# RWKV token operands kept in DRAM by operand and head half, in runs of 1 KB

## The chip, the cores and the metric

The kernel runs on one NeuronCore of a Trainium2 chip, in float32 throughout. The metric is the device time of one execution in microseconds (us). Five engines take their instructions in order, each from its own queue, and wait for each other through semaphores: TensorE (PE in the profile; PEld is its weight load), VectorE (DVE), ScalarE (ACT), GpSimd (POOL) and SyncE (SP). SyncE computes nothing and issues most of the transfers between DRAM and the on-chip memory (SBUF); 16 DMA engines carry them out.

## The reference, cut to what matters

One layer of a backbone over 2048 latent tokens and 256 context tokens, width 1024. The token-mixing half projects the tokens, runs two groups of recurrent heads in both directions (HGRN2 and RWKV-7), and projects back; the other half is a mixture of experts. The change lies in the RWKV-7 group, 8 heads of 64. Per head and direction it keeps a 64 x 64 state and, token by token, computes

```
def step(s, inp):
    rt, wt, kt, vt, kkt, at = inp
    sa = jnp.einsum('nbhij,nbhj->nbhi', s, kkt)
    s = (s * wt[..., None, :] - sa[..., :, None] * (kkt * at)[..., None, :]
         + vt[..., :, None] * kt[..., None, :])
    return s, jnp.einsum('nbhij,nbhj->nbhi', s, rt)
```

and the readout normalises the sum of both directions and adds `sum(r * k * r_k) * v` to it, before a gate:

```
yn = ((y - mu) * lax.rsqrt(var + RW_GN_EPS)).reshape(y.shape[:-2] + (D_RW,)) * gn_w + gn_b
bonus = jnp.sum(r * k * r_k, -1, keepdims=True) * v
return (yn + bonus.reshape(bonus.shape[:-2] + (D_RW,))) * g
```

## The kernel before

The program is a list of stages with a barrier between them: `modulation`, `rw_projection`, `hg_projection_and_prep`, `masks`, `scans`, `readout`, `experts`, `combine`. They hand data on through tensors in DRAM (`scratch`, L2538). The one that the change is about is `rw_tm` (L2555): for both directions and 36 steps of 64 tokens it holds three token operands, beta, kappa and v, as rows of 512 values per token. A row's 512 values are 4 pairs of heads (`NPAIR`), in each pair 2 heads ("halves"), in each head 64 values.

**Prep** (`RwkvPrep`, L887; in the stage `hg_projection_and_prep`). It works on 128 tokens (two steps) at a time, 18 half rounds in all. TensorE transposes v, beta and kappa into PSUM banks (L1093, L1103); ScalarE copies each bank to SBUF (`act`: v at L1027 into `vt`, beta and kappa at L1054 into `tm`); SyncE stores them (`store`: v at L958, four stores, for two steps in two directions; beta and kappa at L972, two stores per direction). Each store moves the 64 partitions of one step. ScalarE writes `vt` and `tm` again one half round later, behind a wait for the stores. The HGRN2 projection runs beside it in the same stage.

**Scans** (`RwkvScan`, L1307, beside `HgrnScan`). A step takes the 64 tokens of both directions in chunked form: two gram products (`gram`, L1422; the first needs the step's loads, L1413), a mask on VectorE (L1560), an inverse built up in levels (`cross` L1443, `grow` L1451 and L1454, with ScalarE at L1504, VectorE at L1575 and GpSimd at L1544 in between), while the chain of the step before (`rhs`, `solve`, `out`, `state`) is done in the same round. The order on TensorE is the list `RW_ORDER` (L1299), with the direction alternating; the tasks of the HGRN2 scan, which has steps of 128 tokens, are merged into it by given times (`both_scans`, L1603). So each HGRN2 step goes with two RWKV steps, and its output products (L450 to L459) come at the end of every second RWKV step. The head halves sit on the two halves of the partitions: h = 0 on 0 to 63, h = 1 on 64 to 127.

The loads are SyncE's (`sync`, L1337): for step n and each direction one load of the operands `rw_in` (L1343) and one of the tokens for each half (L1345), all three counted by one semaphore. There are two buffers; the loads of step n wait until the state of step n-2 is written (L1341). Behind the loads of every first step of a pair come those of the HGRN2 scan (L353, L354).

```
tok = S["rw_tm"][d, bass.ds(n, 1)].rearrange("n s x (j h e) -> h s (n x) j e", h=2, e=RW_C)
for h in range(2):
    sp.dma_start(self.tm[u][d][h * RW_C:(h + 1) * RW_C], tok[h]).then_inc(got, 16)
```

So a token load takes for each of 64 tokens (s) and 3 operands (x) four pieces of 64 values, 256 B each, that lie 512 B apart in DRAM.

**Readout** (`Readout`, L1657). For tiles of 128 tokens SyncE loads the scan outputs and v (L1732), two tiles ahead. ScalarE scales v by head (`v_scale`, L1804, eight instructions, L1808), VectorE adds the bias to it in place (`variance`, L1850), normalises y and adds that sum to it (`rw_gate`, L1860).

Of the kernel before, what the change touches and what calls it, by code (L numbers as in the profile page):

```python
# [26 lines left out]
ALU = mybir.AluOpType  # L27
# [3 lines left out]
P = 128  # L31
# [716 lines left out]
class HgProjection:  # L748
# [112 lines left out]
    def pe(self, pe, g, b):  # L861
        nc, s, NO = self.nc, self.s, self.NO
        for o, (kind, j, c0) in enumerate(HG_OUTS):
# [5 lines left out]
            for k in range(KD):  # L869
# [7 lines left out]


PREP_USES = [("decay0", 0, "act"), ("decay1", 1, "act"), ("a", 2, "act"), ("gate", 3, "act"), ("norm", 0, "dve"), ("v", 1, "act"),
             ("beta0", 2, "act"), ("kappa0", 3, "act"), ("beta1", 0, "act"), ("kappa1", 1, "act"), ("bonus", 2, "dve")]  # L880
# [6 lines left out]
class RwkvPrep:  # L887
# [60 lines left out]
    def store(self, sp, q, ahead):  # L948
# [7 lines left out]
        for c in range(2):  # L956
            for d in range(2):
                sp.dma_start(S["rw_tm"][d, bass.ds(self.step_of(q, d, c), 1), :, 2, :].rearrange("n s e -> s (n e)"),  # L958
                             self.vt[c * RW_C:(c + 1) * RW_C, :]).then_inc(s["v_stored"], 16)
        if ahead:  # L960
# [7 lines left out]
        for d in range(2):  # L968
            sp.wait_ge(s["act_emptied"], ACT_USES * q + 5 + 2 * d + 2)
            sp.sem_inc(turns, 1)  # L970
            for c in range(2):
                sp.dma_start(S["rw_tm"][d, bass.ds(self.step_of(q, d, c), 1), :, 0:2, :].rearrange("n s x e -> s (n x) e"),  # L972
                             self.tm[d][c * RW_C:(c + 1) * RW_C]).then_inc(s[f"tm_stored{d}"], 16)
        sp.wait_ge(s["b_ready"], q + 1)
# [22 lines left out]
    def act(self, act, q, b):  # L997
# [28 lines left out]
        wait(act, s["v_stored"], 64 * q)  # L1026
        nc.scalar.activation(self.vt[:], self.ps[1][:], ACT.Copy).then_inc(s["act_emptied"], 1)  # L1027
        yield 0.31
# [11 lines left out]
        for d in range(2):  # L1040
            yield 0.57 + 0.14 * d
            act.wait_ge(s["w_ready"], 2 * q + d + 1)
            wait(act, s[f"w_stored{d}"], 32 * q)
            for x, src in enumerate((self.bt[d], self.pi[d])):
                row = self.w[d][:, :, HEAD + x * XW:HEAD + (x + 1) * XW].rearrange("p c (j t) -> p j c t", t=RW_C)
                ins = nc.scalar.activation(row, src[:].rearrange("p j (c t) -> p j c t", t=RW_C), ACT.Copy)
            ins.then_inc(s["row_ready"], 1)
            yield 0.62 + 0.14 * d
            for i in range(2):
                use = 6 + 2 * d + i  # L1050
                filled(use)
                if i == 0:
                    wait(act, s[f"tm_stored{d}"], 32 * q)
                nc.scalar.activation(self.tm[d][:, i, :], self.ps[PREP_USES[use][1]][:], ACT.Copy).then_inc(s["act_emptied"], 1)  # L1054

# [251 lines left out]
class RwkvScan:  # L1307
# [29 lines left out]
    def sync(self, sp, n, u):  # L1337
        S = self.S
        for d in range(2):
            s, got = self.s[d], self.loaded[u][d]  # L1340
            wait(sp, s["s_ready"], n - 1)  # L1341
            tok = S["rw_tm"][d, bass.ds(n, 1)].rearrange("n s x (j h e) -> h s (n x) j e", h=2, e=RW_C)
            sp.dma_start(self.row[u][d][:], S["rw_in"][d, bass.ds(n, 1)].rearrange("n p x -> p (n x)")).then_inc(got, 16)  # L1343
            for h in range(2):
                sp.dma_start(self.tm[u][d][h * RW_C:(h + 1) * RW_C], tok[h]).then_inc(got, 16)  # L1345

# [310 lines left out]
class Readout:  # L1657
# [4 lines left out]
    def __init__(self, nc, m, A, S, K):  # L1662
# [8 lines left out]
        self.y = [[sb(f"rw_y{u}{d}", [P, 2, NPAIR, RW_C]) for d in range(2)] for u in range(2)]  # L1671
        self.hg, self.rg, self.v, self.bo = two("hg_g", [P, D_HG]), two("rw_g", [P, D_RW]), two("v", [P, D_RW]), two("bonus", [P, RH])
        self.yn, self.sq, self.sq2 = sb("y_sum", [P, D_RW]), sb("squares", [P, D_HG]), sb("squares_rw", [P, D_RW])
        self.hs, self.hr, self.heps = sb("hg_mean_sq", [P, HH]), sb("hg_rstd", [P, HH]), sb("hg_eps", [P, HH])
# [44 lines left out]
    def load(self, sp, i, u):  # L1719
# [7 lines left out]
        for cc in range(2):  # L1727
            q = slice(cc * RW_C, (cc + 1) * RW_C)
            for d, n in ((0, 2 * i + (4 + cc)), (1, (RW_STEPS - 1 - cc) - 2 * i)):
                sp.dma_start(self.y[u][d][q].rearrange("t h j e -> t h (j e)"),  # L1730
                             S["rw_y"][d, bass.ds(n, 1)].rearrange("n (h t) j e -> t (n h) (j e)", h=2)).then_inc(c, 16)
            sp.dma_start(self.v[u][q], S["rw_tm"][0, bass.ds(2 * i + (4 + cc), 1), :, 2, :].rearrange("n s e -> s (n e)")).then_inc(c, 16)  # L1732
        sp.dma_start(self.hg[u][:], S["hg_g"][bass.ds(i * P + CTX, P), :]).then_inc(c, 16)
# [70 lines left out]
    def v_scale(self, act, i, u):  # L1804
        act.wait_ge(self.s[f"loaded{u}"], self.got(i, u))
        for h in range(RH):
            q = slice(h * RW_C, (h + 1) * RW_C)
            ins = self.nc.scalar.activation(self.v[u][:, q], self.v[u][:, q], ACT.Copy, scale=self.bo[u][:, h:h + 1])  # L1808
# [36 lines left out]
    def variance(self, dve, i, u):  # L1845
# [3 lines left out]
        dve.wait_ge(s["v_scaled"], i + 1)  # L1849
        o.link(V.tensor_tensor(self.v[u][:], self.v[u][:], self.half["gn_b"][:], ALU.add))  # L1850
        dve.wait_ge(s["y_squared"], i + 1)
        V.tensor_reduce(self.yv[:], self.sq2[:].rearrange("p (h e) -> p h e", h=RH), AX.X, ALU.add).then_inc(s["var_ready"], 1)

    def rw_gate(self, dve, i, u):
# [4 lines left out]
        o.link(V.tensor_tensor(yn[:], yn[:], self.half["gn_w"][:], ALU.mult))  # L1859
        o.link(V.tensor_tensor(yn[:], yn[:], self.v[u][:], ALU.add))  # L1860
        wait(dve, s["mix_turned"], i)
# [676 lines left out]
def scratch(nc, kind=None):  # L2538
# [3 lines left out]
    def t(name, shape, dt=F32):  # L2542
# [11 lines left out]
        "rw_in": t("rw_in", (2, RW_STEPS, P, ROW)),  # L2554
        "rw_tm": t("rw_tm", (2, RW_STEPS, RW_C, 3, D_RW)),  # L2555
        "rw_y": t("rw_y", (2, RW_STEPS, P, NPAIR, RW_C)),
# [77 lines left out]
```

## Time and profile before

| what | us |
|---|---|
| median of three timed runs | 5299.23 |
| lowest and highest of them | 5294.71, 5325.04 |
| profiled execution, its own time | 5331.71 |
| its span, first to last instruction | 5329.8 |
| projection of HGRN2 and prep | from 640 to 1512 |
| scans | from 1536 to 3236 |
| readout | from 3236 to 3620 |
| experts and combine | from 3620 to the end |

The profiled execution is 32 us longer than the median of the timed runs. Times in the rows are counted from the start of its span. TensorE's busy time covers 82% of the span, ScalarE's 23%, VectorE's 42%, GpSimd's 28%; the granted clock of TensorE is 0.913 of full speed in the mean. Idle time of an engine costs something only where the next work of the chain waits for it.

### The profile page before, as it was taken

Reading aid. Unit: us, or ns where it says so; the run is one execution under the profiler, and the core shown is the slowest. Engines: PE = TensorE matmul, PEld = TensorE weight load, DVE = VectorE, ACT = ScalarE, POOL = GpSimd, SP = SyncE. Lnnn points to the kernel's source line nnn. Section 1 sums busy time; section 2 is a strip of 40 time slices with the busy share of each in tenths; the row PEclk is TensorE's granted clock in tenths of the full one; section 3 lists DMA queues with packets and bytes.
Section 4 is the critical chain, followed back from the end, with each engine's and each line's share of the span. In section 5 each row is a group of like instructions: output and inputs, shape, how many; then the busy total and the mean of one; then the engine's idle time right before and its main releaser. Section 6 shows DMA issues by size and latency. Waiting matters only on the chain. (4 is left out here: it accounts for less than half of the span.)

```text
span 5329.8 us, 123036 instructions
## 1 busy us (share of the span) xinstructions
PE 4381.7 (82%) x47298; PEld 2984.8 (56%) x47298; DVE 2250.0 (42%) x4072; ACT 1214.9 (23%) x3101; POOL 1510.6 (28%) x1933
## 2 busy tenths in 40 slices
PE   3998799899969888988888885875699999999950
PEld 1877666666658777877777773443233333333320
DVE  1112176666644544544445444887111111111138
ACT  0001044443433333333333332321000000000000
POOL 0000011011125544545445453443222212222210
PEclk7999899999989999999999997987899999999975
DMA  9312255555533232232322325432757798887864
GB/s 302 126 58 71 67 184 194 163 179 187 167 94 90 70 82 62 70 90 70 88 60 68 89 70 149 141 132 82 291 228 283 323 370 365 363 364 325 340 242 185
DMA packets 365510, 917.20 MB, mean 172 GB/s; under 512 B 181121, under 2 KB 220417, under 8 KB 332065
## 3 DMA queue, kind: packets, MB, share of 16 engines
q1 hardware_dynamic: 310208, 760.24, 41.2%
q0 software_dynamic: 47392, 133.02, 7.1%
q10 hardware_dynamic: 7488, 17.83, 0.9%
q8 instruction: 326, 5.34, 0.4%
q14 instruction: 96, 0.78, 0.0%
HBM read 951.35 MB, written 211.26 MB: 218 GB/s over the span
## 5 line engine op out<-in xcount | busy, mean ns | idle before, releaser
L2405 PE MATMUL exp_gate_up<-exp_w_gate,exp_rows_and_rowsT 128*64 128x512 f32 x1664 | 773.2, 624 | 89.9 <-DMA exp_w_up<-in_moe_w_up_dram 89.0
L2405 PE MATMUL exp_gate_up<-exp_w_up,exp_rows_and_rowsT 128*64 128x512 f32 x1664 | 773.9, 624 | 0.0
L2405 PEld LDWEIGHTS exp_gate_up<-exp_w_gate,exp_rows_and_rowsT 128*64 128x64 f32 x1664 | 235.9, 144 | 592.7 <-issue 592.7
L1544 POOL TENSOR_TENSOR rw_A_level<-rw_A_rho_beta,const_level_masks 128x256 f32<-128x256 f32 x432 | 336.7, 795 | 705.4 <-DVE rw_A_rho_beta L1560 428.8
L721 PE MATMUL rwp_product<-rwp_hT,rwp_w_rw 128*128 128x256 f32 (+1 forms) x2016 | 443.9, 383 | 0.0
L874 PE MATMUL hgp_product<-hgp_hT,const_w_hg 128*128 128x256 f32 x1728 | 410.4, 394 | 26.6 <-DMA hgp_hT<-s_hT 15.8
L2359 DVE TENSOR_TENSOR exp_hidden<-exp_hidden,exp_gate_up 64x512 f32<-64x512 f32 x104 | 71.9, 692 | 821.9 <-ACT exp_hidden L2340 821.9
L721 PEld LDWEIGHTS rwp_product<-rwp_hT,rwp_w_rw 128*128 128x128 f32 (+1 forms) x2016 | 380.9, 189 | 61.2
L874 PEld LDWEIGHTS hgp_product<-hgp_hT,const_w_hg 128*128 128x128 f32 x1728 | 337.6, 199 | 87.8 <-DMA hgp_hT<-s_hT 16.3
L2429 PE MATMUL exp_down<-exp_w_down,exp_hiddenT 128*64 128x512 f32 x1664 | 380.0, 598 | 1.1
L1575 DVE TENSOR_TENSOR rw_inverse<-rw_inverse,rw_inverse_bank 128x512 f32<-128x512 f32 x288 | 196.5, 685 | 356.8 <-PE rw_inverse_bank L1454 354.8
L2340 ACT ACTIVATE exp_hidden<-exp_gate_up 64x512 f32<-64x512 f32 x104 | 61.2, 588 | 1075.1 <-PE exp_gate_up L2405 1075.1
L2313 POOL DMA_INDIRECT s_yb<-exp_out,exp_row_slot x104 | 104.2, 1002 | 677.2 <-PE exp_rows_turned L2391 552.2
L1451 PE MATMUL rw_inverse_bank<-rw_inverse,rw_X 64*64 64x64 f32 x5760 | 246.2, 227 | 60.3 <-ACT rw_X L1504 40.2
L1443 PE MATMUL rw_inverse_bank<-rw_inverse,rw_A_level 64*64 64x64 f32 x5760 | 231.9, 222 | 45.8 <-DVE rw_inverse L1575 37.3
L1451 PEld LDWEIGHTS rw_inverse_bank<-rw_inverse,rw_X 64*64 64x64 f32 x5760 | 211.1, 140 | 74.2 <-issue 68.0
L411 POOL TENSOR_TENSOR hg_scaled_qk<-hg_qkf,hg_exponent 128x256 f32<-128x256 f32 x252 | 217.3, 862 | 121.7 <-ACT hg_exponent L380 121.4
L871 PE MATMUL hgp_product<-const_w_hg,hgp_hT 128*128 128x512 f32 x576 | 251.6, 592 | 0.0
L2009 PE MATMUL read_projected<-read_w_out,read_mixT 128*128 128x512 f32 x512 | 235.9, 621 | 4.1 <-DVE read_w_out L1874 2.9
L1504 ACT ACTIVATE rw_X<-rw_inverse_bank 128x256 f32<-128x256 f32 x360 | 135.2, 380 | 452.9 <-PE rw_inverse_bank L1443 447.3
L1443 PEld LDWEIGHTS rw_inverse_bank<-rw_inverse,rw_A_level 64*64 64x64 f32 x5760 | 199.0, 135 | 67.2 <-issue 58.9
L2405 PEld LDWEIGHTS exp_gate_up<-exp_w_up,exp_rows_and_rowsT 128*64 128x64 f32 x1664 | 235.8, 144 | 0.0
(385 smaller groups left out, 7942.8 us busy)
## 6 DMA issues: line engine op xcount, KB each, us to landing
exp_w_gate<-in_moe_w_gate_dram SPq DMA_DIRECT2D x104, 2048.0 KB
exp_w_up<-in_moe_w_up_dram SPq DMA_DIRECT2D x104, 2048.0 KB
exp_w_down<-in_moe_w_down_dram SPq DMA_DIRECT2D x104, 2048.0 KB
s_rw_in<-prep_operands SPq DMA_DIRECT2D x72, 514.0 KB, 4.1
rw_operands<-s_rw_in SPq DMA_DIRECT2D x72, 514.0 KB, 5.5
rw_tokens<-s_rw_tm SPq DMA_DIRECT2D x144, 192.0 KB, 6.6
hg_qkf<-s_hg_in SPq DMA_DIRECT2D x36, 768.0 KB, 7.9
mod_w<-in_w_mod_dram SPq DMA_DIRECT2D x24, 1024.0 KB, 26.1
```

Of the source, the lines that this page charges most:

```text
L411: nc.gpsimd.tensor_tensor(zk, level_views(k, d, l)[1], dk, ALU.mult)
L721: mm = nc.tensor.matmul(mp[o % 2][0:width, 0:GROUP], w_in[:, k, c0 - 5 * D_HG:c0 - 5 * D_HG + width], hT[b][:, k, :], start=(k == 0), stop ...
L871: mm = nc.tensor.matmul(self.mp[o % 4][:], self.hT[b][:, k, j * P:(j + 1) * P], self.w[:, k, c0:c0 + D_HG], start=(k == 0), stop=(k == KD ...
L874: mm = nc.tensor.matmul(self.mp[o % 4][:, 0:GROUP], self.w[:, k, c0:c0 + P], self.hT[b][:, k, :], start=(k == 0), stop=(k == KD - 1))
L1443: i = nc.tensor.matmul(self.pa[d][q, 0, j, :], self.al[d][l % 2][q, j, :], self.rt[u][d][q, 1, j, :], start=True, stop=True)
L1451: i = nc.tensor.matmul(self.pa[d][q, 0, j, :], self.x[d][q, j, :], self.rt[u][d][q, 0, j, :], start=True, stop=True)
L1504: nc.scalar.activation(self.x[d][:], self.pa[d][:, 0], ACT.Copy).then_inc(s["x_ready"], 1)
L1544: nc.gpsimd.tensor_tensor(self.al[d][l % 2][:], self.ar[u][d][:, :, 0, :], self.K["lvc"][:, d, l, :].unsqueeze(1).broadcast_to([P, NPAIR, ...
L1575: V.tensor_tensor(rt[:], rt[:], self.pa[d][:], ALU.add).then_inc(s["r_ready"], 1)
L2009: mm = self.nc.tensor.matmul(self.py[j][:], self.mT[:, k, :], self.w_out[:, k, j * 512:(j + 1) * 512], start=(k == 0), stop=(k == KD - 1))
L2405: i = nc.tensor.matmul(pgu[u][q:q + BLK], xT[:, k, r * BLK:(r + 1) * BLK], w[r][:, k, :], start=(k == 0), stop=(k == KD - 1))
L2429: i = nc.tensor.matmul(pd[u][c * 64 + x:c * 64 + x + BLK], hT[u][:, k, x:x + BLK], wd[r][:, k, c * 512:(c + 1) * 512], start=(k == 0), sto ...
```

## The change

`rw_tm` in DRAM is now ordered by operand, head half, token and then the 4 x 64 values of that half, so that the values of one token, operand and half are 256 consecutive floats, 1 KB. What writes and reads it follows:

- Two helpers, `by_pair` and `by_half`, view a row of 512 in the order pair, half, element, where the row is stored by pair and by half.
- In prep ScalarE's copies out of PSUM (v, beta, kappa) write the row by half; the same 512 values, in other places. SyncE's stores take two (v) or four (beta and kappa) runs of 1 KB per partition, where they took one of 2 KB or of 4 KB.
- In the scans a token load takes 3 runs of 1 KB per partition, where it took 12 of 256 B. What lies in SBUF there is as before.
- In the readout v is loaded in two runs of 1 KB per partition and lies by half; ScalarE scales the heads at their new places, and VectorE's sum with the bias writes a new tile `v_bias`, by pair.

On every engine the program has the same instructions in the same order as before.

```
+def by_pair(t):
+    return t.rearrange("p (j h e) -> p j h e", j=NPAIR, h=2)
+def by_half(t):
+    return t.rearrange("p (h j e) -> p j h e", j=NPAIR, h=2)
...
-                sp.dma_start(S["rw_tm"][d, bass.ds(self.step_of(q, d, c), 1), :, 2, :].rearrange("n s e -> s (n e)"),
-                             self.vt[c * RW_C:(c + 1) * RW_C, :]).then_inc(s["v_stored"], 16)
+                sp.dma_start(S["rw_tm"][d, bass.ds(self.step_of(q, d, c), 1), 2].rearrange("n h s e -> s (n h) e"),
+                             self.vt[c * RW_C:(c + 1) * RW_C].rearrange("s (h e) -> s h e", h=2)).then_inc(s["v_stored"], 16)
...
-                sp.dma_start(S["rw_tm"][d, bass.ds(self.step_of(q, d, c), 1), :, 0:2, :].rearrange("n s x e -> s (n x) e"),
-                             self.tm[d][c * RW_C:(c + 1) * RW_C]).then_inc(s[f"tm_stored{d}"], 16)
+                sp.dma_start(S["rw_tm"][d, bass.ds(self.step_of(q, d, c), 1), 0:2].rearrange("n x h s e -> s (n x h) e"),
+                             self.tm[d][c * RW_C:(c + 1) * RW_C].rearrange("s x (h e) -> s (x h) e", h=2)).then_inc(s[f"tm_stored{d}"], 16)
...
-        nc.scalar.activation(self.vt[:], self.ps[1][:], ACT.Copy).then_inc(s["act_emptied"], 1)
+        nc.scalar.activation(by_half(self.vt[:]), by_pair(self.ps[1][:]), ACT.Copy).then_inc(s["act_emptied"], 1)
...
-                nc.scalar.activation(self.tm[d][:, i, :], self.ps[PREP_USES[use][1]][:], ACT.Copy).then_inc(s["act_emptied"], 1)
+                nc.scalar.activation(by_half(self.tm[d][:, i, :]), by_pair(self.ps[PREP_USES[use][1]][:]), ACT.Copy).then_inc(s["act_emptied"], 1)
...
-            tok = S["rw_tm"][d, bass.ds(n, 1)].rearrange("n s x (j h e) -> h s (n x) j e", h=2, e=RW_C)
+            tok = S["rw_tm"][d, bass.ds(n, 1)].rearrange("n x h s e -> h s (n x) e")
-                sp.dma_start(self.tm[u][d][h * RW_C:(h + 1) * RW_C], tok[h]).then_inc(got, 16)
+                sp.dma_start(self.tm[u][d][h * RW_C:(h + 1) * RW_C].rearrange("s x j e -> s x (j e)"), tok[h]).then_inc(got, 16)
...
+        self.vb = sb("v_bias", [P, D_RW])
...
-            sp.dma_start(self.v[u][q], S["rw_tm"][0, bass.ds(2 * i + (4 + cc), 1), :, 2, :].rearrange("n s e -> s (n e)")).then_inc(c, 16)
+            sp.dma_start(self.v[u][q].rearrange("s (h e) -> s h e", h=2),
+                         S["rw_tm"][0, bass.ds(2 * i + (4 + cc), 1), 2].rearrange("n h s e -> s (n h) e")).then_inc(c, 16)
...
-            q = slice(h * RW_C, (h + 1) * RW_C)
+            at = (h % 2) * NPAIR + h // 2
+            q = slice(at * RW_C, (at + 1) * RW_C)
...
-        o.link(V.tensor_tensor(self.v[u][:], self.v[u][:], self.half["gn_b"][:], ALU.add))
+        o.link(V.tensor_tensor(by_pair(self.vb[:]), by_half(self.v[u][:]), by_pair(self.half["gn_b"][:]), ALU.add))
...
-        o.link(V.tensor_tensor(yn[:], yn[:], self.v[u][:], ALU.add))
+        o.link(V.tensor_tensor(yn[:], yn[:], self.vb[:], ALU.add))
...
-        "rw_tm": t("rw_tm", (2, RW_STEPS, RW_C, 3, D_RW)),
+        "rw_tm": t("rw_tm", (2, RW_STEPS, 3, 2, RW_C, NPAIR * RW_C)),
```

## Rows read from the trace of the kernel before

**Rows 1.** Busy time by window: us, busy us (instructions) per engine, PE clock, DMA share, GB/s
```profile
640.00:1512.00 872.00, 783.72 (x3312) 560.49 (x3312) 559.30 (x792) 359.68 (x793) 87.60 (x162) 0.96 0.54 175
1536.00:3236.00 1700.00, 1484.84 (x34679) 1318.43 (x34681) 823.04 (x1461) 578.29 (x1512) 870.65 (x1080) 0.95 0.29 75
```
**Rows 2.** Waits, 1600 to 3240 us: who, for whom, us, times, longest us
```profile
PE rw_inverse_bank L1422 <- DMA rw_tokens<-s_rw_tm: 35.2, 19, 2.8
PE hg_score_psum L429 <- issue: 20.2, 22, 2.7
PE rw_inverse_bank L1451 <- issue: 16.0, 13, 2.8
...
POOL rw_A_level L1544 <- DVE rw_A_rho_beta L1560: 396.7, 47, 28.4
```
**Rows 3.** SyncE's waits in the scans, and its timeline: start us, us, what
```profile
SPq L1343 <- DVE rw_state L1585: 1363.8, 34, 57.5
...
1944.46 0.33 SPq L1343 DMA_DIRECT2D rw_operands<-s_rw_in  x1
...
1947.12 1.28 SPq L1345 DMA_DIRECT2D rw_tokens<-s_rw_tm  x2
...
1984.73 0.34 SPq L1343 DMA_DIRECT2D rw_operands<-s_rw_in  x1
```
**Rows 4.** TensorE's timeline at first grams: start us, us, what [idle before]
```profile
1547.73 5.38 PE L1422 MATMUL rw_inverse_bank<-rw_operands 64*64 64x128 f32 x48 [2.38 <-DMA rw_tokens<-s_rw_tm]
...
1953.25 1.09 PE L1422 MATMUL rw_inverse_bank<-rw_operands 64*64 64x128 f32 x16
...
1956.19 1.09 PE L1422 MATMUL rw_inverse_bank<-rw_operands 64*64 64x128 f32 x16 [1.85 <-DMA rw_tokens<-s_rw_tm]
...
2013.10 1.96 PE L1422 MATMUL rw_inverse_bank<-rw_operands 64*64 64x128 f32 x32
```
**Rows 5.** DMA packets from 1944 to 1958 us, and the window of the burst
```profile
DMA packets 3522, 2.13 MB, mean 152 GB/s; under 512 B 3200, under 2 KB 3200, under 8 KB 3520
...
1946.00:1956.00 10.00, 7.14 (x180) 6.21 (x176) 5.82 (x10) 3.77 (x10) 5.33 (x7) 1.00 0.92 204
```
**Rows 6.** Packets from 1988 to 1989 us; windows of token loads, 1 KB loads, v stores
```profile
DMA packets 910, 0.23 MB, mean 229 GB/s; under 512 B 910, under 2 KB 910, under 8 KB 910
...
1988.00:1989.00 1.00, 1.00 (x36) 0.93 (x34) 1.00 (x2) 0.00 (x0) 1.00 (x3) 1.00 1.26 229
...
766.00:767.00 1.00, 1.00 (x6) 0.90 (x5) 0.76 (x2) 0.38 (x1) 0.00 (x0) 1.00 1.07 380
...
1380.00:1382.00 2.00, 2.00 (x6) 0.95 (x5) 1.87 (x3) 0.58 (x1) 0.00 (x0) 1.00 0.92 236
```
**Rows 7.** Windows at half clock (PE clock is third from the end); TensorE's timeline
```profile
1673.00:1676.00 3.00, 2.69 (x34) 2.69 (x36) 0.67 (x2) 0.00 (x0) 0.66 (x1) 0.50 0.02 5
...
3178.50:3181.50 3.00, 3.00 (x50) 2.77 (x47) 2.23 (x4) 0.38 (x1) 2.22 (x3) 0.50 0.02 5
1895.00:1908.00 13.00, 12.95 (x60) 8.42 (x60) 1.97 (x6) 0.60 (x1) 0.00 (x0) 0.50 0.44 156
...
2653.00:2672.00 19.00, 19.00 (x83) 11.81 (x81) 1.60 (x6) 1.20 (x2) 0.00 (x0) 0.50 0.27 99
...
2461.75 1.40 PE L429 MATMUL hg_score_psum<-hg_scaled_qk 128*64 128x64 f32 x11 [2.14 <-issue]
```
**Rows 8.** Groups by line and form: xcount, busy us, mean ns of one
```profile
L1054 ACT ACTIVATE prep_tokens<-prep_bank 128x512 f32<-128x512 f32 x68 | 37.6, 592 | 20.7 <-PE prep_bank L1103 20.1
...
L1046 ACT ACTIVATE prep_operands<-prep_decay 128x512 f32<-128x512 f32 x34 | 21.5, 632 | 49.9 <-DVEq L1200 49.9
...
L1839 DVE TENSOR_TENSOR read_y_sum<-read_rw_y 128x512 f32<-128x512 f32 x15 | 11.1, 739 | 9.5 <-DMA read_bonus<-s_rw_bonus 9.5
...
L1850 DVE TENSOR_TENSOR read_v<-read_v,read_gn_b 128x512 f32<-128x512 f32 x15 | 10.4, 691 | 10.6 <-ACT read_v L1808 10.6
```
**Rows 9.** DMA issues: count, KB each, median us to landing
```profile
s_rw_tm<-prep_tokens SPq DMA_DIRECT2D x72, 256.0 KB, 7.1
```

## The prediction

> **What bounds the kernel now.** I read the stages by window first [rows 1]. The change touches three of them: the projection and prep stage (640 to 1512 us), the scans (1536 to 3236 us) and the readout after it. The experts and the combine stage, from 3620 us on, don't touch the tokens. The scans are the longest: 1700 us, in which TensorE is busy for 1485 us while the DMA engines are busy for 0.29 of the time. So bandwidth as an average bounds nothing there, and the next view is what TensorE waits for in that stage [rows 2]. The largest wait for a transfer is the one of the first gram product (L1422): 35.2 us in 19 waits, for the load of the tokens. Two more rows are waits in which nothing in the program is late ("issue"): 20.2 us at L429 and 16.0 us at L1451.
>
> The third view is the queue of SyncE [rows 3]. Its loads for step n wait until the state of step n-2 is written (1363.8 us of waiting in 34 waits: they go out the moment the buffers are free), and then come in one burst: operands, two token loads, operands, two token loads. The fourth is TensorE's order of time behind such a burst [rows 4]. The step of the pair that starts behind the HGRN2 output products has 28 us from its first load (1984.73) to its first gram (2013.10), and waits for nothing. The other step has 9 us: direction 0 starts at 1953.25, and direction 1, loaded last, at 1956.19, after an idle 1.85 us. There are 17 steps of this second kind in the stretch of [rows 2], so one loses 35.2 / 17 = 2.07 us.
>
> Is that wait on the path? TensorE takes its instructions in order, so the score products of the other scan stand behind the waiting gram; VectorE masks its result; GpSimd waits 396.7 us for that mask [rows 2]. The next loads go out when this step's state is done. Everything in the step starts from the grams, so I count what the wait loses as won in full.
>
> **The change part by part.** No instruction is added, removed or reordered on any engine; shapes and addresses change.
>
> (a) The token loads of the scans. Before, a load is 64 partitions x 12 runs of 256 B, 768 packets; now 64 x 3 runs of 1 KB, 192 packets. A step has four such loads: 786 KB, 3072 packets before, 768 after. The burst [rows 5] has 3522 packets and 2.13 MB, of which 3200 are under 512 B, and keeps the engines busy at 0.92 for 10 us. How much sooner does it land? The trace has no token load in 1 KB runs, so I bound it. In a microsecond with 256 B packets alone, 910 of them moved at 229 GB/s with a busy share of 1.26 [rows 6], so a packet takes 1.26 x 16 us / 910 = 22 ns. In a microsecond of 1 KB packets (the loads of prep's raw columns, 128 partitions) it is 380 GB/s at 1.07, 371 packets of 46 ns [rows 6].
> By rate: 786 KB at 229 GB/s is 3.4 us, at 380 it is 2.1 us; 1.4 us sooner. By engine time: 3072 x 22 / 16 = 4.25 us against 768 x 46 / 16 = 2.2 us; 2.0 us sooner. The low end is the nearest row with 64 partitions, the stores of v in 2 KB runs at 236 GB/s [rows 6]: 3.3 us, nothing won. The high end: at 204 GB/s the burst moves 2.04 MB in 10 us; if the 1.25 MB that aren't tokens took their 3.3 us at 380 GB/s, tokens cost 6.7 us now and 2.1 then, 4.6 us sooner, and all of the wait is gone. I take 1.7 us, between the two middle values, which is below the 2.07 us lost: 17 x 1.7 = 29 us. Ends: 2 and 35 us. If more than the wait goes, the next thing late is TensorE itself, which reaches the second gram at 1954.34.
>
> The Trainium skill (DMA: Bandwidth & Descriptors, "Why small descriptors are slow") gives a fixed overhead of about 3 cycles per packet, 11 cycles for 256 B. By that a 1 KB run costs 35 cycles instead of 44, a fifth less. The rows above show more than that, 46 ns against 4 x 22 ns. By the page the tokens would land 0.2 x 3.4 = 0.7 us sooner; that result is the first rival below.
>
> (b) At the start of the scans the two directions' first grams wait for the same loads, the second 2.38 us behind the first [rows 4]. Two directions of 1.7 us: 3 us.
>
> (c) The granted clock. Seven of those waits are followed by about 3 us (once 6) at the lower level, 1.2 GHz, before it is 2.4 GHz again; the first and the last stand in [rows 7]. 24 us at half clock cost 12 us if TensorE alone counts, nothing if the chain through the other engines does. I take 5.
>
> (d) The waits with no releaser. Some 36 us at L429 and L1451 [rows 2]. The one at 2461.75 [rows 7] is in the burst of a step of the other kind: TensorE breaks off in the middle of 16 products, with nothing late, and runs the next 13 us at 1.2 GHz. I read it as instructions that come late, through the same DMA engines. Four such stretches of 12 to 19 us stand in the scans, the first and the last in [rows 7], 57 us in all, worth up to 28 us. A burst that is 1.7 us shorter of 10 leaves less to collide with; bounds are all of it (64 us won) and as much lost, if the longer packets hold an instruction packet up. Nothing in the rows decides; I take a sixth of the 36 waited, 5 us, and nothing for the long stretches.
>
> (e) Prep. 90 copies from PSUM (72 of prep_tokens, 18 of v) write pairs permuted. Flat from PSUM takes 592 ns, the permuted copy of the operands 632 [rows 8]: 90 x 0.04 = 4 us on ScalarE, which is busy 360 of 872 us [rows 1]; hidden by that idle time, 4 us if not. The token stores go from 4 KB runs to four of 1 KB, those of v from 2 KB to two. A store lands after 7.1 us [rows 9], and its buffer is next written a half round later, 872 / 18 = 48 us. Bounds on landing are half of 7.1 us (1 KB runs at 380 GB/s) and double; it costs 0 either way, since the rest of the half round hides it, and 7 us once, at the stage's end, if that cover is gone.
>
> (f) Readout. The loads of v have twice the packets, and are issued two tiles ahead: 0. The sum of v and the bias reads and writes by pair and half: the sum of y in that form takes 739 ns, this one 691 [rows 8]: 16 x 0.05 = 1 us, on VectorE, which sets this stage: -1 us. The scale of v (L1808) takes other columns, the same number.
>
> Sum: 29 + 3 + 5 + 5 - 1 = 41 us. The profiled execution took 5331.7 us (span 5329.8): 5291. The median of the three timed runs is 32 us lower, so I take the same 41 us from it: 5299.2 - 41 = 5258 us.
>
> **The rivals.**
> 1. The tokens hardly land sooner: 64 partitions bound the rate (236 GB/s against 229), or the overhead per packet is small. For it: the store row. Against: packet times of 22 and 46 ns. At 0.7 us: 12 + 1 + 2 + 2 - 1 = 16 us, 5283. A load that stays as it was (the run split again on its way) belongs here too, at 5299.
> 2. The bursts were worse than their token waits: with them shorter, half of (d) goes as well, and all of (a) and (c). 35 + 3 + 12 + 18 + 14 = 82 us: 5217. For it: the longest idle times without a releaser, 2.7 and 2.8 us [rows 2], are longer than the token wait itself. Against: the HGRN2 loads follow at once and keep the engines busy anyway.
> 3. Slower: an instruction packet meets the longer packets at every step behind which the HGRN2 products stand, not at 4 of 17. TensorE then idles 2 us more and runs 13 us at 1.2 GHz, as at 1895 [rows 7]: 8.5 us for each of 13 more, 111 us, less the 41: 5369. It decides from five such steps on. For it: at 2461.75 the clock fell behind such an idle time [rows 7]. Against: these loads make the engines busy for less time, not more.
>
> **How the numbers follow.** The forecast has 0.50, with a range of its own from 5230 to 5285; rival 1 has 0.27 (0.20 at 5283, 0.07 at 5299), rival 2 0.15, rival 3 0.08. A measurement here tells about 1%, 53 us, from no change, so faster means below 5246. Faster: all of rival 2 and 0.18 of the forecast, 0.33. Slower: rival 3 and a little for the spread of the runs, 0.09. Same: 0.58. The range runs from the middle of rival 2 to above the unchanged time: 5205 to 5300.
>
> **What would show it.** Right: DMA packets under 512 B in the scans fall by the 36 x 3072 = 110,592 of the token loads; rw_tokens lands nearly 2 us sooner in the median; the wait of L1422 for tokens falls from 35.2 us below 10; the scans take about 1660 us; prep and readout stay within 3 us. Wrong: the token wait is unchanged or has become one for rw_operands of the same size; or it is gone and the stage is no shorter, because the "issue" rows or the stretches at 1.2 GHz have grown by as much.

## The result, and the profile after

The changed kernel takes 5269.1 us (median of 8, 5252.6 to 5281.4) against 5297.0 us before (8, 5291.8 to 5325.0): a ratio of 0.9938, 95% interval 0.9916 to 0.9960. That is 28 us by the medians and 33 by the ratio, 0.5 to 0.6%, less than the 1% that the prediction counts as a difference. The forecast was 5258 us, 41 us less than before.

The two profiled executions are 73 us apart (5331.7 and 5258.5 us), more than twice the difference of the medians; the one of before is longer than all eight of its timed executions. So this pair of profiles overstates the change, and each kernel was profiled a second time (below). First the rows that answer to those of before. The view by window, prep and the scans; columns as in [rows 1]:

```profile
638.00:1510.00 872.00, 784.07 (x3312) 560.71 (x3312) 558.96 (x792) 359.57 (x793) 87.49 (x162) 0.96 0.55 175
1534.00:3176.00 1642.00, 1449.66 (x34695) 1293.61 (x34697) 826.90 (x1462) 578.54 (x1512) 871.80 (x1080) 0.97 0.26 78
```

Prep is as long as it was, with the same busy time on every engine. The scans took 1642 us, 58 less than in [rows 1], with the same instructions; TensorE's busy time fell by 35 us, its granted clock went from 0.95 to 0.97. As no instruction was removed, I take the busy time that went for time at 1.2 GHz: by the clock's records there are 82 us less of that in the scans, and TensorE's busy time would fall by half of them, 41 us.

The waits from 1600 to 3180 us, which answer to [rows 2] (lines of the scans are 10 further down):

```profile
POOL rw_A_level L1554 <- DVE rw_A_rho_beta L1570: 356.6, 44, 24.4
...
PE rw_inverse_bank L1432 <- DMA rw_tokens<-s_rw_tm: 28.1, 18, 2.5
...
PE hg_score_psum L429 <- issue: 15.4, 19, 3.0
PE rw_inverse_bank L1461 <- issue: 10.6, 11, 3.1
```

The wait for tokens is still there: 28.1 us in 18, after 35.2 in 19. The two waits with no releaser went from 36.2 to 26.0 us.

The DMA issues of the whole run, and all its packets:

```profile
DMA packets 303045, 917.20 MB, mean 174 GB/s; under 512 B 70528, under 2 KB 169216, under 8 KB 269600
...
rw_tokens<-s_rw_tm SPq DMA_DIRECT2D x144, 192.0 KB, 5.8
s_rw_tm<-prep_tokens SPq DMA_DIRECT2D x72, 256.0 KB, 7.3
```

and the same view of before:

```profile
DMA packets 365510, 917.20 MB, mean 172 GB/s; under 512 B 181121, under 2 KB 220417, under 8 KB 332065
...
rw_tokens<-s_rw_tm SPq DMA_DIRECT2D x144, 192.0 KB, 6.6
```

The change does what it says: before, 181,121 packets were under 512 B, so 110,593 have gone, the 36 x 3072 of the token loads and one. But a token load lands after 5.8 us in the median where it took 6.6. That is 0.8 us sooner; I had counted on 1.7, and named nearly 2 as the sign of being right.

One step behind its burst, SyncE and TensorE in the view by time (the pair to [rows 4]):

```profile
2374.53 0.33 SPq L1353 DMA_DIRECT2D rw_operands<-s_rw_in  x1
...
2377.26 1.40 SPq L1355 DMA_DIRECT2D rw_tokens<-s_rw_tm  x2
...
2382.11 1.09 PE L1432 MATMUL rw_inverse_bank<-rw_operands 64*64 64x128 f32 x16
...
2385.24 1.09 PE L1432 MATMUL rw_inverse_bank<-rw_operands 64*64 64x128 f32 x16 [2.04 <-DMA rw_tokens<-s_rw_tm]
```

From the first load to direction 1's gram it is 10.7 us here. Over the 17 steps of this kind the median went from 11.4 to 10.7 us, 0.7 sooner (0.8 in the second pair of profiles). Direction 0's gram came sooner too, by 0.3 us in the mean of either pair, so the distance of the two grams, and with it the wait, shrank by some 0.45 us only.

Prep's copies and the sum of v and bias, by line and form (the second from the readout alone), to [rows 8]:

```profile
L1064 ACT ACTIVATE prep_tokens<-prep_bank 128x512 f32<-128x512 f32 x72 | 39.7, 592 | 21.4 <-PE prep_bank L1113 20.7
...
L1863 DVE TENSOR_TENSOR read_v_bias<-read_v,read_gn_b 128x512 f32<-128x512 f32 x16 | 11.0, 690 | 7.9 <-ACT read_v L1821 7.9
```

Permuting cost neither engine anything: 592 ns and 690 ns, as before.

### The profile page after: what moved, and what is told of

The parts are those of the page before. It is cut to its first block and busy times, and to the rows that moved or that the text cites. A ratio compares the mean times of both kernels' runs of the same rounds, so it can differ in the third digit from the quotient of the medians.

```text
span 5256.6 us, 123036 instructions
## 1 busy us (share of the span) xinstructions
PE 4345.0 (83%) x47298; PEld 2960.0 (56%) x47298; DVE 2252.9 (43%) x4072; ACT 1214.9 (23%) x3101; POOL 1512.4 (29%) x1933
```

## The experiments

Three numbers are read from each profile of the scans, from 60 us after their start: the idle time of TensorE (idle times over 0.4 us) for tokens, its idle time with no releaser (in brackets the part that falls in a burst, the DMA engines busy for over 0.6 of the idle time and the microsecond ahead), and the time at 1.2 GHz, summed from the clock's records. The expectations use earlier forms of the sum that comes out: with 1552 us and a half, then with 1534 us and 0.4. Over all 14 profiles it is

scans = 1535 us + 1.04 x (token and no-releaser waits) + 0.39 x (time at 1.2 GHz),

and no profile is off by more than 6.6 us, while the scans go from 1590 to 1702 us. It is a fit of three numbers to 14 profiles: it says what the time goes with, and measures no cause by itself. Ratios are to the kernel before, executed side by side. A profile is one execution and can lie off its kernel's median: the one of two128 is its shortest (5217.9 us, median 5246.5), the one of three128 among its longer ones (5230.3, median 5217.0).

```
kernel          ratio (95% interval)      tokens  no releaser  1.2 GHz  scans, us
before          1                          34.7   61.1 (31.6)   160     1701.9
before, again                              34.1   48.6 (22.9)   113     1666.9
changed         0.9938 (0.9916, 0.9960)    28.1   47.9 (22.2)    85     1643.5
changed, again                             25.8   47.7 (22.5)   109     1654.5
late_before     0.9960 (0.9939, 0.9981)     0     63.4 (35.6)   116     1646.3
the same, again                             0     64.8 (37.2)    99     1644.3
late_after      0.9914 (0.9883, 0.9945)     0     65.4 (33.7)   106     1645.3
one128          0.9975 (0.9953, 0.9996)     6.4   80.0 (54.2)   150     1676.6
two128          0.9909 (0.9876, 0.9942)     4.0   45.9 (21.0)    55     1604.7
three128        0.9857 (0.9814, 0.9899)    16.7   34.9 (8.3)     61     1613.7
third           0.9821 (0.9790, 0.9853)     1.3   34.2 (6.1)     41     1589.6
bytoken         0.9942 (0.9919, 0.9965)    26.3   56.0 (28.3)   106     1661.5
late_two128     0.9914 (0.9880, 0.9947)     0     63.0 (31.4)   126     1646.9
late_spread     0.9951 (0.9932, 0.9969)     0     74.4 (26.6)    96     1649.7
```

Of the idle time with no releaser, the part outside the bursts is 25 to 32 us in 13 of the 14 profiles, whatever the loads (48 in late_spread); what the experiments move is the part inside.

**What the wait with no releaser is.** The trace answers this without a new kernel. It lists a DMA queue of the kind "instruction" with packets of 16 KB; in the changed kernel there are 273 of them between 1600 and 3120 us, one for every 246 matmuls and weight loads of TensorE in the mean (30 instructions of all other engines). There 45 idle times without a releaser lie between 1600 and 3120 us, and each one ends 1.1 to 2.0 us after such a packet has landed; so do all 52 of before and all 56 of one128. Of the 97 other idle times of the changed kernel 5 do. One of them in one128, TensorE by time:

```profile
2904.46 0.69 PE L429 MATMUL hg_score_psum<-hg_scaled_qk 128*64 128x64 f32 x16
...
2908.24 1.98 PE L1460 MATMUL rw_inverse_bank<-rw_inverse,rw_X 64*64 64x64 f32 x32 [3.09 <-issue]
```

and the DMA queues from 2905 to 2907 us (packets, MB, share of 16 engines):

```profile
q1 hardware_dynamic: 452, 0.69, 95.5%
q0 software_dynamic: 20, 0.07, 8.5%
q8 instruction: 1, 0.02, 3.0%
```

Queue q1 carries the loads and fills the engines. The one instruction packet started at 2905.8 us, 0.6 us into the idle time, and took 0.97 us, no more than such packets do elsewhere (1.04 us in the mean of that run). So it wasn't slow on its way; it started late. The Trainium skill (Runtime: NRT & Kernel Launch, "Instruction fetch mechanics") says that a 16 KiB block is fetched while the one before it runs and that crossing to it is mostly hidden. The trace agrees by count, 45 idle times on 273 packets in the changed kernel, but these cost TensorE 48 us there, and up to 80 us in the others (one128).

**Take the token wait away: late_after and late_before.** The grams read the operands alone; the tokens are first read by the right-hand sides, a step later. Both directions' operands go out first, the tokens have a semaphore of their own:

```diff
+            wait(sp, self.s[d]["s_ready"], n - 1)
+            sp.dma_start(self.row[u][d][:], S["rw_in"][d, bass.ds(n, 1)].rearrange("n p x -> p (n x)")).then_inc(self.loaded[u][d], 16)
+        for d in range(2):
+            got = self.tokens_in[u][d]
...
+            pe.wait_ge(self.tokens_in[w][d], 16 * (n - 1 - w) + 32)
```

> The changed kernel, with the first grams waiting for the operands alone (a semaphore of its own for the tokens, awaited by the right-hand sides one step later, and both directions' operands loaded ahead of the tokens). Theory W (the wait of the second direction's gram for its tokens is on the path): the 28 us that are left of it in the changed kernel's scans go, 2 to 3 us more at their start, 5269 - 30 = 5239 us. Rival R (something else is as late, so the wait only changes its name): 5260 to 5269 us, and the first gram then waits for its operands or the sum of idle times in the scans stays.

> The kernel before, its 256 B runs kept, with the same edit as the run late_after. Theory W (what the 1 KB runs win is the token wait and no more): with no token wait in either, this kernel and late_after agree within 5 us, both near 5240 us. Rival C (the 1 KB runs win mostly by shorter bursts, in which instructions come late and after which TensorE stands at 1.2 GHz): this kernel is 15 to 25 us slower than late_after, and the idle times without a releaser and the time at 1.2 GHz are longer here.

Measured: late_after 5251.6 us (5231.8 to 5280.1), late_before 5280.1 us (5254.5 to 5302.6). The waits of TensorE from 1600 to 3130 us in late_after:

```profile
PE hg_score_psum L429 <- issue: 30.5, 31, 2.8
...
PE rw_inverse_bank L1464 <- issue: 10.7, 9, 2.1
```

and from 1600 to 3120 us in late_before:

```profile
PE hg_score_psum L429 <- issue: 35.6, 35, 2.7
...
PE rw_inverse_bank L1454 <- issue: 6.0, 7, 1.3
```

The token wait is gone from both. All of it (35 us) is worth about 21 us to the kernel before, the 28 us left in the changed kernel about 13 (5297 x the difference of the ratios). So the wait is on the path of the kernel before, as theory W says; the 13 us are not clear of noise, as the two intervals overlap. About half of the wait is given back: in late_after the row of L429 has doubled. The edit also sends both directions' operands closer together (0.87 us apart in the median, 2.10 in the changed kernel), and no run parts that from moving the wait. Theory W's other forecast, that the two kernels agree within 5 us, fell: with no token wait in either they are 28 us apart by the medians and 24 by the ratios, where the change itself gains 28 and 33. So most of the change's gain is not the token wait, as rival C says. Its 15 to 25 us hold by the ratios; the longer idle times and the longer time at 1.2 GHz that it names don't show in the profiles:

> The run late_before once more, for a second profile: its first was of an execution of 5260 us, its median is 5280. Theory C (without any token wait, 256 B runs cost by late instructions and at 1.2 GHz): a typical execution has more of these two than late_after (34 us in bursts, 106 us at 1.2 GHz) by together some 20 us of time. Rival: equal, and the difference of the medians lies elsewhere, outside the scans.

Measured: 5256.7 us, again an execution much shorter than the kernel's median, and again as long in the scans as late_after. Theory C speaks of a typical execution, and neither profile is one. What stands is the clock of the timed executions: 0.9163 in the mean for late_before, 0.9189 for late_after, which is 2 x 0.0026 x 5270 = 27 us less at 1.2 GHz, worth 0.39 x 27 = 11 us. The rest of the 28 (or 24) is not explained.

**The same two kernels once more.**

> The kernel before once more, for a second profile: the one on which the prediction rests was of its longest execution (5332 us, median 5297). Theory: the token wait is there in every execution alike (33 to 37 us), what differs from one to the next is instructions that come late in bursts and the time at 1.2 GHz, so this profile has less of these two than the first (32 and 160 us), and scans = 1534 + (token and late-instruction waits) + 0.4 x (time at 1.2 GHz) holds within 8 us. Rival: the token wait itself varies by 10 us or more.

> The changed kernel once more, for a second profile. Token wait 26 to 30 us as in the first; where its time is nearer to the median (5269) than the first profile's 5259, the time at 1.2 GHz is above 85 us. The second profiles of the two kernels then differ by about 28 us, with 7 us of it in the token wait and the rest in late instructions and at 1.2 GHz.

Measured: 5280.8 and 5272.0 us, single executions. The waits from 1600 to 3180 us, before:

```profile
PE rw_inverse_bank L1422 <- DMA rw_tokens<-s_rw_tm: 34.9, 19, 3.5
...
PE rw_inverse_bank L1451 <- issue: 16.8, 15, 2.8
PE hg_score_psum L429 <- issue: 11.7, 17, 1.5
```

and changed:

```profile
PE rw_inverse_bank L1432 <- DMA rw_tokens<-s_rw_tm: 25.8, 17, 2.6
PE hg_score_psum L429 <- issue: 14.3, 18, 2.4
PE rw_inverse_bank L1461 <- issue: 14.2, 14, 1.7
```

The token wait is the one thing that comes out alike in both pairs: 6.6 and 8.3 us less. The rest varies between executions of one kernel: 48 us at 1.2 GHz between the two of before, 24 between the two of the changed kernel, and 9 us of no-releaser time in bursts between the two of before. This second pair is only 9 us apart, not the 28 I expected, and 8.3 of these are the token wait.

**How the tokens are loaded: one128, two128, three128.** The layout stays. Instead of one load per head half over 64 partitions, one, two or three loads over all 128, split by operand (two128 shown):

```diff
-            tok = S["rw_tm"][d, bass.ds(n, 1)].rearrange("n x h s e -> h s (n x) e")
+            tok = S["rw_tm"][d, bass.ds(n, 1)].rearrange("n x h s e -> (h s) (n x) e")
-            for h in range(2):
+            for lo, hi in ((0, 2), (2, 3)):
```

> The changed kernel with both head halves of a direction's tokens in one load over 128 partitions instead of two over 64 (1 KB runs as before; two DMA issues fewer per step). Theory P (64 partitions bound the rate: a microsecond of token packets moved 258 GB/s in the changed kernel, one of prep's 128 partitions 380): 786 KB land in 2.1 instead of 3.0 us, 1 us sooner, and theory I (the row of issues on SyncE, 0.65 us each, sets the end) 1.3 us sooner; either way 17 x 1 to 1.3 = 17 to 22 us off, 5247 to 5252 us, and the wait of the first gram for tokens falls from 28 to about 10 us. Rival B (the bytes of the whole burst bound it): 5265 to 5269 us, wait unchanged.

> The changed kernel with two loads of tokens per direction as before, but each over all 128 partitions (operands 0 and 1 in one, operand 2 in the other), runs of 1 KB: the number of issues is that of the changed kernel, the partitions are those of the run one128. Theory P (partitions): as good as one128, 5247 to 5252 us, and the mean of a 1 KB packet falls from about 65 to 46 ns. Theory I (issues) and rival B (bytes): no change, 5265 to 5269 us.

> As one128 and two128, with three loads per direction (one per operand, all 128 partitions, 1 KB runs): the same bytes and packets, issued over a longer time. Theory F (the denser the burst is issued, the longer an instruction packet waits in it: 54 us with one load per direction, 21 with two): 21 us or less with three; the last load goes out 1.3 us later than in two128, so the token wait comes back by 5 to 15 us; 5245 to 5258 us. Rival (the difference of one128 and two128 is where instruction packets happen to fall): late-instruction waits above 30 us, 5265 us or more.

Measured: 5288.2 us (5272.3 to 5309.4), 5246.5 (5217.9 to 5271.8), 5217.0 (5214.5 to 5232.8). The mean of a 1 KB packet in the scans is 67 ns in the changed kernel and 51, 50 and 52 ns in these: 64 partitions are what makes the packets slow, so theory P is right about the packets, and with it the token wait falls in all three. Its 5247 to 5252 us came out in two128 alone, whose interval overlaps that of the changed kernel. The Trainium skill (SBUF — State Buffer, "Door 1: The DMA port swizzle") offers a reason: partitions 0 to 63 reach one half of the memory's 16 ports, 64 to 127 the other. The packet times agree in direction, a third more over 64 partitions.

Yet one128 is no faster than the changed kernel but slower, which neither P nor I foresaw. Its waits of TensorE, 1600 to 3120 us:

```profile
PE rw_inverse_bank L1460 <- issue: 28.3, 15, 3.4
PE hg_score_psum L429 <- issue: 27.9, 22, 2.8
...
PE rw_inverse_bank L1431 <- DMA rw_tokens<-s_rw_tm: 6.8, 6, 1.9
```

of two128:

```profile
PE hg_score_psum L429 <- issue: 14.4, 21, 1.5
...
PE rw_inverse_bank L1461 <- issue: 11.3, 14, 1.2
...
PE rw_inverse_bank L1432 <- DMA rw_tokens<-s_rw_tm: 4.6, 8, 1.3
```

and of three128:

```profile
PE rw_inverse_bank L1432 <- DMA rw_tokens<-s_rw_tm: 17.2, 17, 1.9
...
PE hg_score_psum L429 <- issue: 8.3, 12, 1.1
...
PE rw_inverse_bank L1461 <- issue: 5.2, 5, 2.5
```

With the same bytes, the wait for instructions in bursts is 54, 21 and 8 us, while direction 1's operands go out 1.10, 1.60 and 2.10 us after direction 0's. What theory F, written for three128, says of the waits held; the time came out below its 5245 to 5258 us. That the spacing of the issues is the cause is not shown: the size of the largest load falls with it (384, 256, 128 KB), and no run parts the two. Spacing alone isn't enough either, as the changed kernel has 2.10 us too, with loads of 192 KB over 64 partitions, and waits 22 us. The wait for tokens came back by 13 us, but three128 is the fastest version that computes everything, ahead of both kernels: 0.9857, with an interval that lies below the changed kernel's. From two128 its interval does not part it.

**Fewer bytes: third.**

```diff
+            some = 3 if isinstance(n, int) and n < 2 else 1
-                sp.dma_start(self.tm[u][d][h * RW_C:(h + 1) * RW_C].rearrange("s x j e -> s x (j e)"), tok[h]).then_inc(got, 16)
+                sp.dma_start(self.tm[u][d][h * RW_C:(h + 1) * RW_C, 0:some].rearrange("s x j e -> s x (j e)"), tok[h][:, 0:some]).then_inc(got, 16)
```

> The changed kernel with a third of its token bytes: after the first two steps only operand 0 of the tokens is loaded, in as many loads as before, so two of three token operands keep old values and those parts of the result aren't computed. Theory B (the bytes of the burst set the end of the token wait and the delay of instruction packets): a burst of four token loads moves 262 instead of 786 KB, 2 us less at 258 GB/s; the token wait falls from 28 to below 5 us, the idle times without a releaser in the bursts from 22 to 12 us, time 5225 to 5240 us. Theory I (the row of issues on SyncE sets the end): the token wait stays above 20 us, 5260 to 5269 us.

Measured: 5204.5 us (5200.4 to 5215.1), more than theory B's best. TensorE's waits, 1600 to 3120 us:

```profile
PE hg_score_psum L429 <- issue: 8.3, 15, 1.1
PE rw_inverse_bank L1462 <- issue: 6.3, 7, 1.7
...
PE rw_inverse_bank L1433 <- DMA rw_tokens<-s_rw_tm: 1.8, 4, 0.9
```

With as many issues as in the changed kernel and 524 KB less in a burst, all three terms fall: 27 us of token wait, 14 of late instructions, 44 us at 1.2 GHz. By the sum that is 1.04 x 41 + 0.39 x 44 = 60 us of the 65 that the median lost. So the bytes of the burst set both kinds of wait, the second as far as it lies in bursts (22 to 6 us), and theory I is out.

**Where the runs lie: bytoken.** Stores as long as before, loads in 1 KB runs:

```diff
-        "rw_tm": t("rw_tm", (2, RW_STEPS, 3, 2, RW_C, NPAIR * RW_C)),
+        "rw_tm": t("rw_tm", (2, RW_STEPS, RW_C, 3, 2, NPAIR * RW_C)),
```

> The changed kernel with its tokens in DRAM by token, operand and head half: a token's row of six runs of 1 KB stays together, so prep stores runs of 4 KB and 2 KB as in the kernel before, and the scans load runs of 1 KB, 6 KB apart, not from one block of 64 KB. Theory L (all of the change's gain is the length of the loaded runs): within 5 us of the changed kernel, 5264 to 5274 us, prep 873 us. Rival S (where the runs lie in DRAM, or the shorter stores, matter as well): 10 us or more to either side.

Measured: 5268.5 us (5245.4 to 5283.9), 0.9942 where the changed kernel has 0.9938. TensorE, 1600 to 3120 us:

```profile
PE rw_inverse_bank L1432 <- DMA rw_tokens<-s_rw_tm: 24.9, 16, 3.3
PE rw_inverse_bank L1461 <- issue: 18.4, 15, 2.3
PE hg_score_psum L429 <- issue: 15.0, 19, 1.4
```

Theory L held: all that the change wins is in the loaded runs. Prep took 873.2 us. Stores cut to 1 KB cost nothing, and 6 KB between the runs neither, as far as intervals of some 12 us to either side can tell.

**Both gains together, and the burst parted: late_two128, late_spread.** The second adds one line to the first, ahead of the token loads:

```diff
+            sp.wait_ge(self.s[d]["masked"], 2 * n + 1)
```

> The edits of late_after and two128 together. By the accounting of the profiles so far (time of the scans = 1552 us + idle times of the first gram for tokens and of instructions without a releaser + half of the time at 1.2 GHz): no token wait (late_after), idle times without a releaser as in two128 (21 us), so no better than two128 by more than its 4 us of token wait: 5240 to 5246 us. If the two gains add in full (13 and 22 us off the changed kernel): 5234 us. Rival F (operands first make one dense burst, in which instructions come later, as in late_after with 34 us of such idle times and one128 with 61): 5255 us or more.

> As late_two128, and SyncE issues each direction's tokens only when that direction's first mask is written, so that a burst is parted in two, operands and then tokens. Theory D (an instruction packet waits behind what a burst has queued, so a shorter burst delays it less): idle times without a releaser fall below 15 us, the time at 1.2 GHz with them, 5220 to 5235 us. Rival: as many instruction packets meet a burst, only elsewhere; as late_two128 within 8 us.

Measured: 5258.4 us (5244.6 to 5268.1) and 5270.8 (5262.1 to 5278.3). The gains don't add: late_two128 has rival F's late instructions (31 us in bursts, 126 us at 1.2 GHz) and is no better than two128. Parting the burst did not help either. TensorE in late_spread, 1600 to 3120 us:

```profile
PE rw_chain_bank L1395 <- issue: 18.6, 5, 4.0
PE rw_chain_bank L1405 <- issue: 18.5, 11, 2.5
...
PE hg_score_psum L429 <- issue: 11.4, 14, 1.4
```

The waits moved to the products of the chain (L1395, L1405). The five at L1395 lie in the burst of tokens, with the DMA engines fully busy (0.99 and more). Those at L1405 mostly don't: in 9 of 11 the DMA engines are under 0.6 busy. Theory D fell: its 15 us are 27, or 74 with those outside the bursts. The rival ("only elsewhere") named what happens at L1395 and not at L1405, which stays open, and the cost is 12 us more than late_two128, above its 8.

## Why the prediction was right, and where it was not

The time (5258 for 5269 us), the class (no difference of 1%) and the range held. The inside of the sum did not, and the sign that the prediction named for itself, a token wait of L1422 below 10 us, did not come: it is 28.1 and 25.8 us.

(a) Tokens, 29 us forecast: about 7 measured, in both pairs of profiles. The step that failed is the size: "By engine time: 3072 x 22 / 16 = 4.25 us against 768 x 46 / 16 = 2.2 us". The 46 ns came from prep's loads over 128 partitions [rows 6]; over 64 a 1 KB packet takes 67 ns (24 before for 256 B). With these the same sum gives 4.6 against 3.2 us, 1.4 us sooner instead of 2.0. The sum by rate, 1.4 us, took the slowest of three microseconds of 256 B packets read from the trace (229, 260, 251 GB/s) and the fastest of three of 1 KB packets (380, 367, 347); their means give 1.0 us. And the rate hardly rose. In the microseconds in which tokens are over 95% of the bytes and the engines over 0.9 busy, its median is 207 and 209 GB/s in the two profiles of before, 213 and 250 in the two of the changed kernel, and 355 and 337 in one128 and two128, over 128 partitions. That is near the 236 GB/s of the row with 64 partitions, which I had as the low end and left. So 0.7 us came of the 1.7, and part of that was not won, since TensorE reached direction 0's gram sooner too. Rival 1 said 0.7 us sooner, which is what came, by its "64 partitions bound the rate" and not by the packet overhead (a fifth less per byte; the packets show 67 against 4 x 24, a third less).

(b) Start of the scans, 3 us: the second gram waited 1.46 us instead of 2.38, and came 9.6 us after the first load instead of 11.9. 2.2 us; right in this pair of profiles. In the second it is 0.8 (10.5 after 11.3).

(c) and (d) Half clock and late instructions, 10 us together with wide bounds: about 17, by the fit. The timed executions have a granted clock of 0.9162 before (57 of them, from the experiments) and 0.9191 after (8): 2 x 0.0029 x 5280 = 31 us less at 1.2 GHz, with some 20 us to either side, times 0.39 is 12. For bytoken, executed beside 22 of before, it is 0.0026 and 11. The four profiles show which stretches went. Those of up to 7 us fell from 99 and 113 us to 75 and 72, and 19 us of the 32 in the mean had a token wait as the longest idle time just before them (31 and 27 us before, 17 and 3 after). That is (c), which I had counted as 24 us and taken at 5 us of time; it was undersized, within its bound of 12. The longer stretches, all behind a wait with no releaser, make no such step: 61 and 0 us before, 10 and 38 after. So "nothing for the long stretches" held, and the four of [rows 7] belong to that one execution. Two of the second profile of the changed kernel, columns as there:

```profile
2427.00:2440.00 13.00, 12.97 (x60) 8.44 (x60) 1.97 (x6) 0.60 (x1) 0.00 (x0) 0.50 0.32 121
3072.00:3085.00 13.00, 12.93 (x64) 8.41 (x63) 2.43 (x8) 0.60 (x1) 0.00 (x0) 0.50 0.40 149
```

A sum built on a single execution cannot tell such a part from a steady one. The late instructions in bursts fell from 27.3 to 22.4 us in the mean of two profiles each, 5 as forecast; with 31.6 and 22.9 in the two of before, that is not shown to be the change's. That these waits end behind an instruction packet was a reading, and is now shown; that loads delay them is shown for the part in the bursts (third, 22 to 6 us), and not for the 25 us and more outside.

(e) Prep at 0 and (f) the readout at -1 us: prep 873.3 us before and after, the readout 448.3 and 446.2, and 447.4 and 447.6 in the second pair, to its last instruction. (In the profile of before that one ends at 3694 us; the 3620 given above as its end is too early, and some 75 us of the readout stand there with the experts.) Right for prep; of the 1 us in the readout the second pair shows nothing.

Together 7 + 2 + 5 + 12 = 26 us of the 28 by the medians, or of the 33 by the ratio, with the 2 and the 5 resting on few profiles. late_before and late_after bear the split out, with a wide interval: 24 us by the ratios (10 to 38) with no token wait in either. Rival 3 is out: with the longer packets no more instructions came late (47.9 and 47.7 us after 61.1 and 48.6).

The time came out 11 us off because two errors of opposite sign, 22 us too much in (a) and 7 too little in (c) and (d), partly cancelled. That part of its nearness is luck.

## What to carry to other kernels

When transfers are cut into longer runs, price the new packet from a row with the same number of partitions: half the partitions made 1 KB packets a third slower here, and loading over all 128 as well, in three issues, won 1.4% where the longer runs alone won 0.6%. Idle times with no releaser inside a burst are worth a look at the instruction queue's packets; a burst of fewer bytes (third), or cut into smaller loads (three128), won at least as much through them and through the clock as through the wait for the data itself. Before a long stretch at half clock goes into a sum, see it in a second profile.

## What was not expected of the hardware

- All 45 idle times without a releaser in the changed kernel's scans ended 1.1 to 2.0 us after a 16 KB packet of the instruction queue had landed. All idle times without a releaser cost 34 us (third, three128: 35) to 80 us (one128) over the runs, depending on loads that move the same or fewer bytes on another queue.
- One load of 384 KB over 128 partitions instead of three of 128 KB, same bytes, same packets: 54 us of late instructions in bursts against 8 and 150 us at 1.2 GHz against 61, in one profile each, and 1.2% of the time by the ratios. Operands issued between them landed later as well. The view of DMA issues of one128 and of three128, 1600 to 3120 us:

```profile
rw_operands<-s_rw_in SPq DMA_DIRECT2D x66, 514.0 KB, 4.7
rw_tokens<-s_rw_tm SPq DMA_DIRECT2D x66, 384.0 KB, 5.9
```

```profile
rw_operands<-s_rw_in SPq DMA_DIRECT2D x68, 514.0 KB, 3.8
rw_tokens<-s_rw_tm SPq DMA_DIRECT2D x204, 128.0 KB, 4.2
```

Whether an instruction packet is asked for late or waits in the engine behind the loads can't be read from these traces; that the idle time ends behind it, and how much there is for which burst, can.
